# Splitting 19 small loads over two queues at the head of a two-block kernel, and holding back the eight modulation loads until they have landed

**Profiler page.** How to read it: one execution, slowest core, us unless ns; L and a number is a source line. 1 busy time by engine, 2 the same in 40 slices (tenths; PEclk the granted TensorE clock), 3 DMA queues, 4 the chain that set the end, 5 groups by cost and what they waited for, 6 DMA issues and landing times.

```text
span 2154.7 us, 44056 instructions
## 1 busy us (share of the span) xinstructions
PE 2015.4 (94%) x19103; PEld 1899.2 (88%) x19103; DVE 1422.8 (66%) x1707; ACT 966.4 (45%) x1093; POOL 227.8 (11%) x195
## 2 busy tenths in 40 slices
PE   5899999999998999999999999999999988999996
PEld 4899999987765999999999899999989868989976
DVE  3646777779878976777755564456775745776553
ACT  2433443343332654333543453446545634744641
POOL 1000000010003201000000000000440001241000
PEclk9999999999998979999999999999989998998998
DMA  9777868853322526888655535554544514543510
GB/s 333 243 271 266 282 220 295 293 179 99 97 82 77 173 100 216 293 292 295 230 179 192 176 123 176 187 184 140 185 130 119 172 32 130 177 140 119 157 60 20
DMA packets 270811, 384.16 MB, mean 178 GB/s; under 512 B 8441, under 2 KB 230727, under 8 KB 270679
## 3 DMA queue, kind: packets, MB, share of 16 engines
q1 hardware_dynamic: 246983, 293.59, 42.5%
q0 software_dynamic: 22288, 85.02, 11.2%
q10 hardware_dynamic: 1408, 3.59, 0.4%
HBM read 381.06 MB, written 1.11 MB: 177 GB/s over the span
## 4 chain that ended last, share of the span: by engine, by line
PE 77%; DVE 13%; ACT 5%; issue 4%; DMA 1%; SPq 0%; POOL 0%; DVEq 0%; ACTq 0%; POOLq 0%
PE bank L696 22%; PE bank L697 21%; PE bank L698 21%; DVE w_hl L1884 2%; ACT w_hl L1430 2%; DVE conv_acc L2214 1%; PE bank L754 1%; DVE e_long L2265 1%; PE bank L780 1%; DVE scratch L1918 1%; PE bank L703 1%; PE bank L1216 1%; PE bank L782 1%; PE bank L785 1%; PE bank L1168 1%
## 5 line engine op out<-in xcount | busy, mean ns | idle before, releaser
L1884 DVE TENSOR_TENSOR w_hl<-raw,w_hl 128x2048 fp32r<-128x2048 f32 (+1 forms) x281 | 655.3, 2332 | 387.6 <-ACT w_hl L1430 387.3
L1430 ACT ACTIVATE w_hl<-raw 128x2048 fp32r<-128x2048 f32 (+1 forms) x281 | 532.5, 1895 | 220.7 <-PE bank L698 214.3
L696 PE MATMUL bank<-u_hl,w_hl 128*128 128x256 f32 x2080 | 591.5, 284 | 8.2 <-issue 8.1
L697 PE MATMUL bank<-u_hl,w_hl 128*128 128x256 f32 x2080 | 586.6, 282 | 0.0
L698 PE MATMUL bank<-u_hl,w_hl 128*128 128x256 f32 x2080 | 586.3, 282 | 0.0
L696 PEld LDWEIGHTS bank<-u_hl,w_hl 128*128 128x128 f32 x2080 | 394.3, 190 | 18.3 <-issue 14.1
L697 PEld LDWEIGHTS bank<-u_hl,w_hl 128*128 128x128 f32 x2080 | 394.4, 190 | 1.9 <-issue 1.9
L698 PEld LDWEIGHTS bank<-u_hl,w_hl 128*128 128x128 f32 x2080 | 394.2, 190 | 0.0
L696 PE MATMUL bank<-h_hi,w_hl 128*128 128x256 f32 x800 | 226.6, 283 | 4.0 <-DVE h_lo L1981 4.0
L697 PE MATMUL bank<-h_lo,w_hl 128*128 128x256 f32 x800 | 225.8, 282 | 0.0
L698 PE MATMUL bank<-h_hi,w_hl 128*128 128x256 f32 x800 | 225.7, 282 | 0.0
(11 more groups left out here) (411 smaller groups left out, 3825.6 us busy)
## 6 DMA issues: line engine op xcount, KB each, us to landing
ada<-in_ada_w POOLq DMA_DIRECT2D x72, 1024.0 KB, 6.9
raw<-in_w_in SPq DMA_DIRECT2D x60, 1024.0 KB, 5.2
raw<-in_ffn_w_gate SPq DMA_DIRECT2D x55, 1024.0 KB, 7.2
raw<-in_ffn_w_up SPq DMA_DIRECT2D x55, 1024.0 KB, 5.3
raw<-in_ffn_w_down SPq DMA_DIRECT2D x55, 1024.0 KB, 5.1
raw<-in_ssd_w_in SPq DMA_DIRECT2D x20, 1024.0 KB, 5.3
raw<-in_w_out SPq DMA_DIRECT2D x16, 1024.0 KB, 5.0
raw<-in_ssd_w_out SPq DMA_DIRECT2D x8, 1024.0 KB, 5.0
```

The costliest lines, as they stand in the source:

```text
L696: pe.matmul(out_, wh, xh, start=start, stop=False, skip_group_check=True)
L697: pe.matmul(out_, wh, xl, start=False, stop=False, skip_group_check=True)
L1430: nc.scalar.activation(whi[slot][:, 0:n], raw[slot][:, 0:n], ACT.Copy).then_inc(S["hi_done"], 1)
L1884: ve.tensor_tensor(wlo[slot][:, 0:n], raw[slot][:, 0:n], whi[slot][:, 0:n].bitcast(F32), ALU.subtract)\
```

**Starting point.**

| | us |
|---|---|
| median of 3 runs | 2156.49 |
| lowest and highest of them | 2156.21, 2158.38 |
| the profiled execution, its own time | 2156.38 |
| its span, first to last instruction | 2154.7 |
| PE busy in it | 2015.4 (94%) |
| DVE busy | 1422.8 (66%) |
| ACT busy | 966.4 (45%) |
| POOL busy | 227.8 (11%) |
| moved by DMA | 384.16 MB, mean 178 GB/s |

**Computes.**

```python
sc, scc = silu(c), silu(c_ctx)
m  = (sc  @ ada_w[i] + ada_b[i])      # nine vectors of 1024 for x
mc = (scc @ ada_w[i] + ada_b[i])      # and nine for the context
...
h = h + 0.5 * mc[2] * swiglu(modulate(h, norm_g[i, 0], mc[0], mc[1]), wg, wu, wd)
x = x + 0.5 * m[2]  * swiglu(modulate(x, norm_g[i, 0], m[0], m[1]), wg, wu, wd)
# modulate(x, g, shift, scale) = rmsnorm(x, g) * (1 + scale) + shift
```

**Modification.** SP issues only the 11 row loads of tiles 0 to 3. The 8 of tile 4 are issued by ACT, behind the constants and the two inputs. POOL waits until all 19 row loads have landed, and only then issues the eight `ada_w` loads. Nothing else differs.

```diff
@@ SyncE @@
             for name, (t, at, n) in ROWS.items():
-                sp.dma_start(rows[at:at + n, t, :], row_src[name]).then_inc(S["rows_in"], 16)
+                if t < ROW_TILES - 1:
+                    sp.dma_start(rows[at:at + n, t, :], row_src[name]).then_inc(S["rows_in"], 16)
             ffn(0)
@@ GpSimd @@
             pool.memset(scv[:, :, :], 0.0).then_inc(S["set_up"], 1)
+            pool.wait_ge(S["rows_in"], 16 * len(ROWS))
             for q in range(ADA_FIRST):
                 load_ada(q, q, 0)
@@ ScalarE @@
             act.dma_start(x_in[1][:, :, :], a["x"][0].rearrange("(i p) d -> p i d", p=P)).then_inc(S["x_in"], 16)
+            for name, (t, at, n) in ROWS.items():
+                if t == ROW_TILES - 1:
+                    act.dma_start(rows[at:at + n, t, :], row_src[name]).then_inc(S["rows_in"], 16)
             act.wait_ge(S["cols_done"], 2)
```

**After the run.** About level: a run takes 0.17% more time than it did.

The changed kernel takes **2161.14 us** (median of 12 runs, 2155.37 to 2167.30), the kernel before beside it 2156.68 us (12 runs, 2155.01 to 2158.38). The ratio is 1.0017, with a 95% interval of 1.0009 to 1.0025: slower by 4.5 us by the medians (0.21%) and by 3.7 us by the ratio (0.17%; the interval is 1.9 to 5.4 us). That is about the 0.2% that I took as the bound of no change, but its interval excludes no change. The profiled execution took 2160.00 us with a span of 2158.3 us.

What follows compares the result with a forecast made beforehand. The prediction took two paths meeting at the head's end as the bound, rows with PE and DMA with chunk 0. DMA 2.1 us later less 0.25 saved gave +1.9 on 2156.38, plus 0.11 for the median: 2158.4 us, range 2155.8 to 2161.5.

Steps and rivals of the forecast that it cites:

- Two paths that meet: At the head's end, rows with PE and DMA with chunk 0 arrive within 0.1 us of each other.
- The end of the data at 10.8: In the DMA queues without POOL's loads, 3.09 MB of constants, inputs and rows end moving at 10.8 us.
- From the last data to the semaphore I take 0.6 us: At the row loads' landing: 0.6 us after the last data, so all rows have landed at 11.4.
- I count nothing beyond their bytes: For ACT's eight row loads behind the inputs: no cost beyond their bytes; 32 KB take 0.3 us.
- eight loads served one by one behind the inputs: Rival on ACT's queue: at 1 us each, rows land 8 us later and the time is 2166.4; chance 0.12.
- The first `ada` load in 5.4 us: After POOL's wait, the first `ada` load lands 5.4 us after 11.4, at 16.8.
- the 2.25 us from the issue to the stream: Within the first `ada` load's 5.4 us landing, 2.25 us pass from the issue until its data stream.
- The rest of the DMA path: Three more `ada` loads at 3.03 us each, fourth landing at 25.9; chunk 0 takes 16.5 us, landing at 42.4.
- The order and sharing of the queues is the same as before: From the fourth `ada` landing on, queues behave as before; the eighth `ada` load lands 2.1 us later, at 39.9.
- The shift goes one to one into the total: From 70 us on PE is always busy, so what the head gains or loses reaches the total unchanged.
- PE's clock: At pair 3, half speed would take 3.9 us instead of 1.95, still covered by the low part; counted as nothing.

Runs made afterwards that it cites:

- two queues only: The changed kernel without POOL's wait, so the row loads only go over two queues; median 2156.10 us, ratio 0.9991 to the kernel before.
- wait for ctx: The changed kernel with POOL waiting for the landing of ctx, the first input, in place of the rows; median 2157.11 us, ratio 1.0001 to the kernel before.
- the run with five loads: The changed kernel with five row loads instead of 19, of the same bytes (two rows more); a single execution, 2156.06 us.
- changed, again: The changed kernel measured once more without an edit; median 2160.85 us, ratio 1.0015 to the kernel before.
- rows ahead of x: The changed kernel with ACT's eight row loads issued between the two inputs; median 2160.09 us, ratio 1.0014 to the kernel before.

**Why the prediction was right, and which term was too small.**

The forecast was 2158.4 us, no measurable change, with a small loss; measured were 2161.14 us, a loss of 4.5 us by the medians and of 3.7 by the ratio, at the upper end of the range (2155.8 to 2161.5). The direction and the mechanism were right, the forecast size (1.9 us) is about half of the measured one or less, and 12 runs could tell the loss from no change. That the time still fell into the range was in part luck: the room above the forecast was 2.8 us for ScalarE's eight trailing loads, whose place behind the inputs turned out not to matter, and the terms that were too small add up to 2.8 us as well.

*Two paths that meet* held. With POOL's wait kept out of the way (two queues only, wait for ctx), the rows came earlier by 1.8 and 6.4 us and the copy by 0.42 and 0.55: chunk 0 kept the head where it was, as the idle time of ACT in the earlier trace rows had said and the chain of waits in the earlier trace rows had not.

*The end of the data at 10.8* was right (11.0).

**The step that failed** is "From the last data to the semaphore I take 0.6 us", with the sentence on the trailing loads, "I count nothing beyond their bytes". The tail was 2.3 us, so the rows landed at 13.3 and not at 11.4. I had taken it from one load of 1 MB, and the row for many small loads was not in the trace; the run with five loads has the 0.7 us that I assumed and rows at 11.45, within 0.1 us of my 11.4. My rival for this, eight loads served one by one behind the inputs, had the right kind of price (0.11 to 0.14 us a load) in the wrong place: without them on that queue the landing was the same, so what was late was not bound to ScalarE's queue.

*The first `ada` load in 5.4 us* took 5.9. For the 2.25 us from the issue to the stream the run shows 1.5 to the first traffic and 2.5 to the full rate. The Trainium skill's 1 us to the first byte (DMA: Bandwidth & Descriptors, Specifications), which would have made the sum smaller, does not hold here when it is counted from the start of the issuing instruction, as the prediction did.

*The rest of the DMA path* was right up to chunk 0: the next three loads took 28.65 - 13.47 - 5.9 = 9.3 us (forecast 9.1), and chunk 0 took 16.5 (DMA issues: KB, us to landing):

```profile
x_in<-in_x ACTq DMA_DIRECT2D x1, 1024.0 KB, 9.5
...
ada<-in_ada_w POOLq DMA_DIRECT2D x1, 1024.0 KB, 5.9
...
raw<-in_ffn_w_gate SPq DMA_DIRECT2D x1, 1024.0 KB, 16.5
```

"The order and sharing of the queues is the same as before" did not hold for the last of the eight `ada` loads: PE's pair 3, which waits for it, starts at 44.43, so it landed 6.6 us after the 37.8 of before, while chunk 0 was only 4.9 late. Pair 3 ended at 47.96 and the low part at 49.51, so this cost nothing.

The errors add up: 1.9 for the landing (13.3 for 11.4), 0.2 from there to POOL's issue, 0.5 for the first load and 0.2 for the next make 2.8, and with the forecast's 1.9 that is 4.7 against the 4.52 seen at the copy.

*The shift goes one to one into the total* as far as the runs can tell: PE's pair 4 starts at 79.23 for 74.89 before, a shift of 4.3, and the medians are 4.5 apart, with an interval of about 2 us to either side. In single profiles the shift at pair 4 differs from that of the copy by up to 1.2 us (changed, again: 5.25 for 4.08).

*PE's clock*: pairs 2 and 3 took 3.10 and 3.53 us instead of 1.95, after waits of 4.00 and 3.55 us; the granted clock is 0.72 on average from 36 to 48, so PE was partly at the lower level of 1.2 GHz. That is as bounded (3.9), and the low part covered it.

**What to carry to other kernels.**

Where a wait is put in front of bulk loads so that small ones get through, count the time in which the DMA engines then move nothing: from the last byte to the semaphore, and from the issue to the next stream. If the engines were full before, that time is lost unless something else hides it; let the wait hang on a transfer that ends while others still flow (here that took the loss away and brought no gain by itself). And before a long landing at the top of the chain of waits is shortened, look for a second path that arrives at the same moment.

**What the runs showed of the hardware that was not expected.**

**The landing of small loads came later with their number, at the same bytes.** It was 0.7, 2.3 and 3.4 us after the last data with 5, 19 and 27 loads of the same 0.29 MB. The number alone does not set it: with rows ahead of x it was 0.8 us after the last row data, also with 19 loads. That would fit a price for the loads that end together, but no run varied this by itself. The Trainium skill (DMA: Bandwidth & Descriptors, Anatomy of one DMA — SWDGE (gpsimd) path) describes, for loads that GpSimd issues, a fixed cost of about 2.0 us per DMA, mostly the receipt of the last write. The row loads are issued by SyncE and ScalarE, and their tail is no constant. That page also says (Queues, rings and completion order) that a semaphore's increment lands only after every earlier write of that DMA engine, across its queues. That would fit both queues being late together, but no run here shows what the engines do in the silent 2.3 us, so the cause stays open.

**A gain can be lost again to PE's clock.** In the run that waits for ctx the copy came 0.55 us earlier, but pair 4 started at 75.23, 0.34 later than the 74.89 of before. The stretch from 65 to 73, first of before and then of that run:

```profile
65.00:73.00 8.00, 5.47 (x33) 5.50 (x34) 6.98 (x13) 7.67 (x10) 0.00 (x0) 0.79 0.49 137
```

```profile
65.00:73.00 8.00, 6.03 (x30) 6.06 (x31) 6.92 (x13) 7.69 (x9) 0.00 (x0) 0.57 0.52 147
```

PE's mean clock is 0.57 instead of 0.79 in it: it ran at the lower level of 1.2 GHz for most of the stretch, and did fewer matmuls (30 for 33) in more busy time. Ahead of it PE had stood idle from 62.1 to 67.0; before, it was from 64.2 to 67.5. The first product after the idle time still came 0.56 earlier than before (66.97 for 67.53), so the 0.9 us were lost between it and pair 4.
